# A hybrid encoder layer on eight cores: the first stage's order of work, and where w_up's copies are made

## The diff under test

Five things change. The prologue squares block b+2 and takes its root, and scales block b+1, in the turn of block b (before: square b+1, scale b). The first value projections of chunks 0 and 1 are computed ahead of the gates' sums and evicted after them. The second transposes of a chunk go to bank `SB1` and no longer to `TB`. Some small gate steps move within a chunk, half of the smallest tile's q and k evictions go to VectorE, and the load of norm_mix_pre is issued before that of the constants. The eleven w_up copies are issued in attention, at every 48th step, and no longer in the chunk loop.

```diff
+        aload(wpre_bc, wpre_bc.ap, vec["norm_mix_pre"].partition_broadcast(P), ALL, "c_wpre")
         aload(cst0, cst0.ap, cst0_d[:, :], ALL, "c_cst0")
-        aload(wpre_bc, wpre_bc.ap, vec["norm_mix_pre"].partition_broadcast(P), ALL, "c_wpre")
...
-        def A_T(b):
+        def A_T(b, tb_=None):
...
-            tb_ = (TB, RB[0])[b % 2] if b < 8 else TB
+            if tb_ is None:
+                tb_ = (TB, RB[0])[b % 2] if b < 8 else TB
...
+        def gates_slot3(s_):
+            sl = slice(8 * s_, 8 * s_ + 8)
+            lps, tps, uL, uT = loctot.ap[:, 0, :, :], loctot.ap[:, 1, :, :], loctot, loctot
             acti(locF.ap[:, sl, :], lps[:, :, 4:12], AF.Copy, [uL], [(locF.u, s_)])
             acti(totF.ap[:, sl, :], tps[:, :, 4:12], AF.Copy, [uT], [(totF.u, s_)])
...
             def V_proj(c, hv):
+                V_ev(c, hv, V_mm(c, hv))
...
+                        if nb_ == 1 and h % 2 == 0:
+                            sts(qkT.ap[:, qk, h, 0:w_], bank(bk)[:, 0:w_], (P ** -0.5) if qk == 0 else 1.0,
+                                [bank_u[bk]], [(qkT.u, (qk, h))])
+                            continue
...
+            A_sc(2)
+            A_sq(3)
+            A_rstd()
             for b in range(2, 8):
-                A_sc(b)
+                if b < 6:
+                    A_sq(b + 2)
                 if b < 7:
-                    A_sq(b + 1)
+                    A_sc(b + 1)
                 A_T(b)
+                A_rstd()
                 if b < 7:
                     K_proj(b - 1)
                 A_G(b - 1)
                 if b == 6:
                     W_cast(2)
+            W_cast(3)
             A_G(7)
             gates_slot(0)
-            W_cast(3)
+            vb0 = V_mm(0, 0)
             gates_slot_b()
+            vb1 = V_mm(1, 0)
             gates_slot_c()
...
             gates_slot2(0, SB1)
-            V_proj(0, 0)
-            V_proj(1, 0)
+            V_ev(0, 0, vb0)
+            V_ev(1, 0, vb1)
+            gates_slot3(0)
             A_sq(8)
             A_sc(8)
+            V_proj(0, 1)
             A_sq(9)
-            V_proj(0, 1)
...
-                    if late is not None:
+                    if late is not None and not fresh:
                         gates_slot_c()
...
+                    if own(c) and fresh and late is not None:
+                        gates_slot_c()
                     I_mm(cn)
...
-                if gs is not None:
+                if gs is not None and not own(c):
                     gates_slot(gs)
                 if tails:
                     A_T(tails[0])
                 if cn is not None:
                     V_proj(cn, 1)
+                if gs is not None and own(c):
+                    gates_slot(gs)
...
                 for b in tails[1:]:
-                    A_T(b)
+                    A_T(b, SB1)
                     A_sc(b + 1)
                     A_sq(b + 2)
+                if late is not None:
+                    gates_slot3(late)
...
-                if 15 <= ip < 15 + NG:
-                    conv_job(ip - 15)
...
                     if n % 48 == 20 and n // 48 < NFC // 2:
                         wdn_job(n // 48)
+                    if n % 48 == 44 and n // 48 < NG:
+                        conv_job(n // 48)
```

More of the change, by code:

```diff
@@ L688, in V_proj, with V_mm @@
             def V_proj(c, hv):
+                V_ev(c, hv, V_mm(c, hv))
+            def V_mm(c, hv):
                 buf, xv = xnT(c * P, P)
@@ L692, in V_proj, with V_ev @@
                          bank_u[bk], [(buf.u, c)] + Wd_(2 + hv))
+                return bk
+            def V_ev(c, hv, bk):
                 v_ = vw[MPOS[c] % 2]
```

## The computation

```python
h = rmsnorm(x, norm_mix_pre)
q_m, k_m, v_m, i_m, f_m, o_m, q_f, k_f, v_f, f_f, g_a, g_b = split(h @ w_in)
# branch A: mLSTM, 4 heads, chunkwise, with input and forget gates
log_i, log_f = softcap(i_m + b_i), log_sigmoid(softcap(f_m + b_f))
h_a = rmsnorm(mlstm_chunkwise(q_m, k_m, v_m, log_i, log_f), ml_head_norm) * sigmoid(o_m)
# branch B: attention, 8 heads, with a cumulative log-forget bias
h_b = forgetting_attention(q_f, k_f, v_f, log_sigmoid(f_f + b_fox_f))
merged = sigmoid(g_a + b_a) * (h_a @ w_branch_a) + sigmoid(g_b + b_b) * (h_b @ w_branch_b)
x = x + rmsnorm(merged @ w_out, norm_mix_post)
# gated MLP with a causal depthwise convolution
a, g = split(causal_dwconv(rmsnorm(x, norm_ffn_pre) @ w_up, conv_w, conv_b))
x = x + rmsnorm((gelu(g) * a) @ w_down, norm_ffn_post)
```

## Baseline

| what | value |
|---|---|
| time, median of 3 runs | 1720.13 us (1717.43 to 1723.8) |
| profiled execution: time, span of its slowest core | 1722.58 us, 1720.7 us |
| spans of cores 0 to 7 | 1705.0, 1709.4, 1720.7, 1704.4, 1717.9, 1711.5, 1717.8, 1710.4 us |
| TensorE (PE) busy | 1627.5 us, 95% of the span |
| VectorE (DVE), ScalarE (ACT), GpSimd (POOL) busy | 48%, 53%, 25% |
| PE in the chain that ended last | 83% |
| PE idle before the attention product of line 1244, all 2112 | 1.4 us |
| copies wup_scr<-w_up, 11 of 1024 KB | 10.3 us each to landing (median) |

### One profiled run, no edit

The page is one execution under the profiler, slowest core; times in us unless marked ns, Lnnn a source line. Parts: engine busy times, 40 slices in busy tenths (PEclk is TensorE's granted clock), DMA queues, the critical chain, the costliest instruction groups (busy, mean ns, idle before and its releaser), DMA issues.

```text
span 1720.7 us, 36342 instructions; the slowest of 8 cores (1704.4 to 1720.7 us)
## 1 busy us (share of the span) xinstructions
PE 1627.5 (95%) x12448; PEld 932.6 (54%) x12448; DVE 828.3 (48%) x1605; ACT 909.4 (53%) x1715; POOL 432.1 (25%) x557
## 2 busy tenths in 40 slices
PE   4789978899999999999998999999999999999998
PEld 2345535455776776776776555555455444444443
DVE  4564535455334334343343222232887387485782
ACT  3565635555576677677778422222665164362461
POOL 1010101101111111111112233232843343343442
PEclk9899989999999999999999999999999999999999
DMA  9361546423622121231222421214574253443421
GB/s 302 124 191 62 78 71 117 81 50 64 101 36 31 27 42 24 33 48 23 33 35 60 105 98 50 98 50 182 155 243 151 62 185 110 135 154 92 147 99 49
DMA packets 102226, 163.22 MB, mean 95 GB/s; under 512 B 72864, under 2 KB 75168, under 8 KB 92832
## 3 DMA queue, kind: packets, MB, share of 16 engines
q1 hardware_dynamic: 78576, 134.50, 25.2%
q0 software_dynamic: 23040, 25.69, 10.4%
q10 hardware_dynamic: 432, 0.72, 0.1%
HBM read 160.63 MB, written 30.15 MB: 111 GB/s over the span
## 4 chain that ended last, share of the span: by engine, by line
PE 83%; DVE 4%; ACT 4%; issue 4%; DMA 3%; POOL 1%; DVEq 0%; ACTq 0%; SPq 0%; POOLq 0%
PE psum L381 51%; PE psum L1100 10%; PE psum L1652 9%; PE psum L1244 6%; PE psum L1575 5%; DVE arena L528 2%; ACT arena L1224 2%; DMA ha_scr<-arena 2%; ACT arena L536 1%; PE psum L513 1%; PE psum L826 1%; DMA arena<-norm_mix_pre 1%; DVE arena L494 1%; POOL arena L351 0%; DMA arena<-wup_scr 0%
## 5 line engine op out<-in xcount | busy, mean ns | idle before, releaser
L381 PE MATMUL psum<-arena 128*128 128x512 bf16 (+3 forms) x6796 | 1128.8, 313 | 42.1 <-ACT arena L536 12.2
L381 PEld LDWEIGHTS psum<-arena 128*128 128x128 bf16 x6796 | 566.0, 99 | 465.2 <-issue 70.8
L1224 ACT ACTIVATE arena<-psum,arena 128x512 bf16<-128x512 f32 (+1 forms) x576 | 371.2, 651 | 143.8 <-PE psum L381 132.3
L1608 DVE SCALAR_TENSOR_TENSOR arena<-psum,arena 128x511 f32<-128x511 f32 x352 | 254.9, 747 | 47.2 <-POOL arena L1597 18.2
L1100 PE MATMUL psum<-arena 128*128 128x512 bf16 (+3 forms) x896 | 219.2, 348 | 3.7 <-DVE arena L1077 2.6
L1077 DVE CAST arena<-psum 128x512 bf16<-128x512 f32 (+3 forms) x164 | 104.2, 642 | 245.6 <-PE psum L1100 133.3
L1244 PE MATMUL psum<-arena 128*128 128x129 bf16 x2112 | 214.1, 220 | 1.4 <-POOL arena L1229 1.2
L1244 PEld LDWEIGHTS psum<-arena 128*128 128x128 bf16 x2112 | 155.4, 98 | 70.1 <-issue 2.6
L1652 PE MATMUL psum<-arena 128*128 128x512 bf16 x704 | 153.1, 379 | 0.3
L1591 ACT ACTIVATE arena<-psum,arena 128x512 f32<-128x512 f32 x176 | 135.5, 778 | 22.2 <-PE psum L381 20.1
L1229 POOL TENSOR_TENSOR arena<-arena 128x128 bf16<-128x128 bf16 x128 | 59.1, 469 | 336.7 <-ACT arena L1224 335.2
(11 more groups left out here) (117 smaller groups left out, 1212.2 us busy)
## 6 DMA issues: line engine op xcount, KB each, us to landing
arena<-wup_scr SPq DMA_DIRECT2D x44, 1024.0 KB, 5.2
arena<-x SPq DMA_DIRECT2D x33, 512.0 KB, 5.0
arena<-w_merge SPq DMA_DIRECT2D x32, 512.0 KB, 5.0
arena<-w_mem SPq DMA_DIRECT2D x12, 1024.0 KB, 9.0
wup_scr<-w_up POOLq DMA_DIRECT2D x11, 1024.0 KB, 10.3
arena<-x SPq DMA_DIRECT2D x8, 1024.0 KB, 7.4
out<-arena SPq DMA_DIRECT2D x15, 512.0 KB, 2.9
arena<-w_fox POOLq DMA_DIRECT2D x24, 256.0 KB, 4.5
```

The lines of the kernel that those rows point to most:

```text
L381: ins = e.matmul(out_ap, lhsT=l, rhs=r, start=(i == 0), stop=(i == n - 1))
L1224: pg.add("act", lambda e: e.activation(out=pt.ap[:, c0:512], in_=bank(lgb)[:, 0:512 - c0], func=AF.Exp, scale=float(P) ** -0.5, bias=bias_ ...
L1608: pg.add("dve", lambda e, ups=ups, yb=yb, cidx=cidx, sh=sh, jw=jw, ag=ag, w_=w_: e.scalar_tensor_tensor(out=yb.ap[:, ag, sh:w_], in0=ups[: ...
```

## A guess before measuring

TensorE was taken to bound the kernel, 95% busy. Gains of 17 to 18 us on every core bring the slowest undisturbed core from 1711.5 to about 1693 us, which sets the end; predicted 1692 us, range 1683 to 1704.

## Timing with the edit

The kernel now needs 0.97% less time.

| what | before | after |
|---|---|---|
| time, median | 1719.05 us | 1703.42 us |
| ratio, 95% interval | | 0.9903 [0.9877, 0.9929] |
| profiled execution: time, slowest core | 1722.58, core 2 1720.7 us | 1704.59, core 5 1703.1 us |
| spans of the other cores | 1704.4 to 1717.9 us | 1689.8 to 1699.3 us |

The change makes the kernel about 1% faster, by some 16 us.

A forecast was written before the change was run, and what follows sets the result against it.

The forecast's parts named there:

- Root two blocks ahead: Prologue, TensorE's wait for the scaled block (line 494): 9.1 us recurs; taking the root two blocks ahead gains 7 us.
- Two value projections into the wait for the gate sums: First stage: the gate sums cost a 4.1 us wait; two value projections of about 1.7 us each fill it, gaining 3.5 us.
- Another PSUM bank for a chunk's second transposes: Line 516: four waits for the shared bank's copy, 9.6 us; another bank gains 7, part returning as waits for VectorE.
- 17 to 18 us on every core: First 340 us: the gain claimed on every core from prologue, gate-sum wait and transpose bank together.
- The store of a branch block behind w_up's copies: Line 525: 12.2 us wait, not on all cores; removing it brings the long even cores down about 30 us in all.
- Copies in attention: Attention: w_up's copies join others of half their size that left 1.4 us of wait before line 1244; nothing added.
- The forecast's own way to the other side: Eleven copies delay attention's weights or masks by some 3 us each, prologue only moves its waits: about 1735 us; slower 0.03.

## Review

### Why the prediction was right in its direction and too high in the gain

The time ends 1% lower, at 1703.42 us, where 1692 us was forecast: the first stage gave what was counted, and attention, for which nothing was counted, took part of it back. That 1703.42 us still lies in the range of 1683 to 1704 us is luck, since the cost that brought it there was counted as nothing.

**Root two blocks ahead (7 us counted): right, a little too much.** The square, root and scale of each block now run one or two blocks ahead. The transposes of the prologue came every 3.8 to 4.2 us from block 3 on, and now come every 2.4 us from block 5 on, where TensorE's own work sets the pace. Those of block 7 start at 39.1 and not at 44.2 us, some 5 us earlier; of this 0.6 us is the first load. The forecast started from 9.1 us of waits, but the longest of them, 2.97 us before block 2, is still there.

**Two value projections into the wait for the gate sums (3.5 us counted): about right.** From block 7's transposes to the first product of the mLSTM's state it took 14.0 us and now takes 11.2 us. The wait itself is only cut from 4.1 to 2.8 us, since VectorE's and ScalarE's chain of small gate steps is still longer than the two projections.

**Another PSUM bank for a chunk's second transposes (7 us counted of 9.6): right.** With the bank alone put back the first stage ended some 6 us later and the kernel took 1712.11 us.

**17 to 18 us on every core: right.** Cores 0, 1, 3 and 7, which had hardly waited for the store, end the first stage 16.5 to 17.3 us earlier. The three terms as measured make some 14 us of it. On core 0 another 3 us is TensorE's own busy time for the same products, 335.06 us before and 332.07 us after, at a mean granted clock of 0.96 and 0.98; the sum had no term for that.

**The store of a branch block behind w_up's copies (12 us on some cores): right as a mechanism.** A block lands in 2.0 us in the median (before, on core 2, 7.0 in the median and 27.44 at worst), and core 2 ends the first stage 29.7 us earlier (30 counted). Core 5, whose 1711.5 us the forecast took for those of an undisturbed core, had in fact waited 2.3 us in the same place as core 2 and ended the first stage at 400.1 us, against 394.5 to 396.7 us on cores 0, 1, 3 and 7. And the cores that are hit are not always the even ones, as the single trace had suggested: in another execution of the kernel before, cores 0, 4 and 7 took 1718.2 to 1722.3 us and core 2 1707.7 us.

**Copies in attention (nothing counted): the step that failed.** The argument was that w_down's copies, half as large, stand at like places and had left 1.4 us of wait before the attention products. That looked at copies of one kind alone, and at waits for operands. The forecast's own way to the other side had the copies delay attention, by some 3 us each, but by its weights or masks; TensorE's wait for the masked steps rose only from 1.2 to 1.9 us. A w_up and a w_down copy 24 steps apart in the program leave GpSimd 2.3 us apart, because nothing makes it wait between masked steps; while the 1.5 MB move, a block of TensorE's instructions comes late, and TensorE pauses for 0.7 to 3.0 us with all its operands there. Attention became 4 to 10 us longer on five of eight cores, and one of those set the end. The eleven w_up copies at other steps of attention, apart from w_down's, gave 512.8 to 513.1 us of attention on all cores and 1695.69 us for the kernel, some 26 us under the kernel before, where the forecast had 28; moving w_down's copies instead gave 1695.7 to 1697.6 us.

**The main cause of the measured 1%** is thus the first stage's new order: it ends 16.5 to 17.3 us earlier even on the cores that had not been held by the store. Moving the copies alone, with the old first stage, was worth nothing: 1724.59 us, ratio 1.0011 [0.9992, 1.0030]. The new order with the copies left in the chunk loop gave 1708.1 and 1696.6 us. The main reason that it isn't 1.5% is the pair of copies.

What made TensorE pause is not shown by a wait, since the profile calls it "issue"; the packets of a queue that loads instructions, q8, show it. This queue moved 48 packets and 0.79 MB in attention on core 5, some 16 KB each. Every pause of more than 0.6 us in attention, fourteen on five cores, ends 0.9 to 1.6 us after such a packet, and pauses near the same time on different cores stand after the same product: the 3322nd on cores 2, 4 and 5, the 4032nd on cores 1, 2 and 4. So TensorE had come to the end of the instructions that it had. The packet in question for the first of these began on cores 2, 4 and 5 when 3300 to 3318 products had started; on core 3, which did not pause, the same packet began at 462.6 us, after some 3243. The Trainium skill ("Runtime: NRT & Kernel Launch", section "Instruction fetch mechanics") states that instructions are fetched in blocks of 16 KiB over a DMA queue, at a cost that is mostly hidden; the trace agrees in the size, and the pauses of up to 3.0 us are the part that isn't hidden. That the copies make these packets late is shown by moving the copies apart, which left no such pause in attention; how they do so is not shown. The Trainium skill ("DMA: Bandwidth & Descriptors", section "Queues, rings and completion order") states that each DMA engine takes its queues in turn by packets, so a fetch would wait behind those of a copy; no run here shows that turn.

A pair of copies isn't the only thing that does it. With w_down's copies moved instead, pauses of up to 3.3 us were left on some cores. And just ahead of attention, at 410.8 us on core 5 and 414.0 us on core 1, TensorE paused for 2.42 and 1.33 us after one and the same product, the 2731st, while attention's first loads were moving and no copy; cores 5 and 7 of the kernel before had such pauses too, of 1.04 and 2.97 us.

Also open is why cores 0, 3 and 7 issued the same pairs and had no pause of more than 0.6 us. The time that a w_up copy takes does not tell: in the median 8.5 to 9.3 us on these three, 14.3 us on core 5, but 8.9 and 9.2 us on cores 2 and 6, which paused. The changed kernel without any of the eleven copies was not measured. And the 3.7 us that core 5 lost after attention were not followed up; they stand in the MLP, where TensorE waited 2.1 us for VectorE (line 1637) and 1.5 us for ScalarE (line 1620).

### What to carry to other kernels

Moving background copies out of one stage moves their cost as well, so look at what else the new stage copies, and at the issuing engine's own queue: an instruction without waits runs as far ahead as that engine is free, and two copies far apart in the program may leave together. A pause of TensorE that no wait explains may be a late block of its instructions, so compare the product at which it stops across cores, and look for a packet of the instruction queue just before it goes on. Measure the stage on every core, since the end is set by the worst one. Where several cores wait by chance for the same thing, do not read from one execution which of them are safe.

### What the runs showed of the hardware that was not expected

Large copies between two places in HBM delayed TensorE itself, with no operand of it among them: a block of its instructions came late, and it paused for 0.7 to 3.0 us. On core 5 the longest pause, of 2.19 us, was also followed by a lower granted clock. The busy time in single microseconds after it (the column after the five engines is the granted clock):

```profile
544.50:546.00 1.50, 1.49 (x18) 1.16 (x18) 0.00 (x0) 0.69 (x1) 0.00 (x0) 0.92 0.06 13
546.00:547.00 1.00, 1.00 (x13) 1.00 (x11) 0.13 (x1) 0.69 (x1) 0.00 (x0) 0.50 0.07 16
547.00:549.00 2.00, 2.00 (x18) 1.73 (x17) 0.56 (x1) 0.37 (x1) 0.00 (x0) 0.50 0.00 0
549.00:550.00 1.00, 1.00 (x17) 0.88 (x15) 0.00 (x0) 0.40 (x2) 0.00 (x0) 0.91 0.00 0
```

From about 546 to 549 us it ran at 0.50, the lower level of 1.2 GHz, after an idle time of 2.19 us; from 547 us on 9 products a microsecond were done, and 17 at the next microsecond's 0.91. On cores 2 and 6 pauses of 2.37 and 2.64 us near 538 us were followed by such a drop too; on cores 1 and 4 pauses of 3.04 and 2.65 us were not.
